# Input projection's column blocks in another order, gate blocks evicted through the sigmoid, gates prepared beside projection and attention

### What is the reference?

```python
qn, kn, vn, qh, zf, zb, ih, gh = split_cols(h @ w_in[l])           # latent tokens, blocks 0..7
qn_c, kn_c, vn_c, qh_c, zf_c, zb_c, ih_c, gh_c = split_cols(hc @ w_in[l])   # context tokens
na_o = neighbourhood_attention(qn, kn, vn, kn_c, vn_c, na_rpb[l])
def log_forget(z, lb):
    return jnp.log(lb_h + (1.0 - lb_h) * jax.nn.sigmoid(z))
def hgrn2_bidir(q, z_fwd, z_bwd, i, lb, s0_fwd, s0_bwd):
    lf_f, lf_b = log_forget(z_fwd, lb), log_forget(z_bwd, lb)
    o_f, s_f = gla_chunked(q, -jnp.expm1(lf_f), i, lf_f, s0_fwd)   # key = 1 - forget gate
    ...
# the context pass gives the two states, the latent pass starts from them
hg_o = rms_norm(o_hl, hg_norm) * jax.nn.sigmoid(gh)
mix = jnp.concatenate([na_o, hg_o], axis=-1) @ w_out[l]
```

### What does the change do?

The blocks are projected, and their weights loaded, in the order 3, 7, 4, 5, 6, 0, 1, 2. ScalarE evicts blocks 4, 5 and 7, latent and context, straight through the sigmoid. The context is normalised in its own buffer, and transposed after the second block instead of the first. The lower bound is computed ahead of the projection, and VectorE applies it to blocks 4 and 5 as they come. GpSimd makes the input gates of the first direction at the start of the attention, and ScalarE takes their logarithms in steps 8 to 11 of it; those of the second direction, whose buffers the attention's values occupy, follow the attention, with VectorE in GpSimd's place. TensorE waits for four logarithms before each direction's products, and all eight parts of the last modulation product come behind `decay`.

```diff
+        IN1_BLOCKS = (3, 7, 4, 5, 6, 0, 1, 2)
@@ PE
-            for c in range(8):
+            for n, c in enumerate(IN1_BLOCKS):
                 project("in1", c, range(4) if c in (1, 2, 4, 5, 6) else range(2), HALF)
-                if c < 4:
+                if n < 4:
...
-                if c == 0:
-                    normalised_T("ctx1", XN)
+                if n == 1:
+                    normalised_T("ctx1", CX)
                     transposed("ctx1")
...
-            for k in range(5):
-                modulation_part("mod2_0", 2, k, 4)
-            pe.wait_ge(log_forget_ready, tally.due(log_forget_ready, 8))
             for d in range(2):
+                pe.wait_ge(log_forget_ready, tally.due(log_forget_ready, 4))
                 for t in range(TT):
                     b = next_bank(("hgc", d, t))
...
-            for k in range(5, KT):
+            for k in range(KT):
                 modulation_part("mod2_0", 2, k, 4)
@@ DVE, projection
+            v.tensor_tensor(row("logit0"), row("logit0"), row("logit1"), ALU.subtract).then_inc(bound_in, 1)
...
+            def forgets(c):
+                for t, z_at in enumerate(forget_gates(c - 4)):
+                    z, tag = R(z_at, HALF), ("in1", c, t)
+                    v.wait_ge(bank_drained[bank_of(tag)], nth(tag))
+                    v.tensor_tensor(z, z, rest, ALU.mult).then_inc(vector_done, 1)
+                    v.wait_ge(vector_done, tally.gave(vector_done))
+                    v.tensor_tensor(z, z, bound, ALU.add).then_inc(forget_ready, 1)
+                    v.wait_ge(forget_ready, tally.gave(forget_ready))
+
+            for n, c in enumerate(IN1_BLOCKS):
+                for t in range(0 if c in (4, 5, 7) else TT):
...
+                elif n in (2, 3):
+                    forgets(c)
@@ DVE, behind the attention
-            for z_at, _k in GATES:
-                z = R(z_at, HALF)
-                v.wait_ge(sigmoid_ready, tally.due(sigmoid_ready))
-                v.tensor_tensor(z, z, oml, ALU.mult).then_inc(vector_done, 1)
-                v.wait_ge(vector_done, tally.gave(vector_done))
-                v.tensor_tensor(z, z, lb, ALU.add).then_inc(forget_ready, 1)
-                v.wait_ge(forget_ready, tally.gave(forget_ready))
+            for z_at, k_at in zip(forget_gates(1), input_gates(1)):
+                ins = v.tensor_scalar(R(k_at, HALF), R(z_at, HALF), -1.0, 1.0, ALU.mult, ALU.add)
+                ins.then_inc(second_input_gate_ready, 1)
+                v.wait_ge(second_input_gate_ready, tally.gave(second_input_gate_ready))
@@ ACT
+            for n, c in enumerate(IN1_BLOCKS):
+                for t in range(0 if c in (4, 5, 7) else 2, 4 if c in (1, 2, 4, 5, 6) else 2):
...
-                    ins = a.copy(R(PC + i * D + (t - 2) * HALF, HALF), result(tag))
+                    ins = a.activation(dst, result(tag), ACT.Sigmoid if c in (4, 5, 7) else ACT.Copy)
...
+            def first_log_forgets(i):
+                if 8 <= i < 12:
+                    a.wait_ge(input_gate_ready, tally.due(input_gate_ready))
+                    log_forget(forget_gates(0)[i - 8])
+
+            a.preload_act_table(ACT.Ln)
+            attention("na", WP, first_log_forgets)
+
+            for z_at in forget_gates(1):
+                a.wait_ge(second_input_gate_ready, tally.due(second_input_gate_ready))
+                log_forget(z_at)
             keep_rows("mod2_0", 0)
             keep_rows("mod2_0", 1)
-            a.activation(R(WP, HALF), R(WP, HALF), ACT.Sigmoid).then_inc(bound_ready, 1)
-            for z in groups:
-                a.activation(z, z, ACT.Sigmoid).then_inc(sigmoid_ready, 1)
...
-            for z in groups:
-                a.wait_ge(forget_ready, tally.due(forget_ready))
-                a.wait_ge(input_gate_ready, tally.due(input_gate_ready))
-                a.activation(z, z, ACT.Ln).then_inc(log_forget_ready, 1)
-                a.wait_ge(log_forget_ready, tally.gave(log_forget_ready))
@@ POOL
-            for z_at, k_at in GATES:
-                g.wait_ge(forget_ready, tally.due(forget_ready))
+            g.wait_ge(forget_ready, 4)
+            g.wait_ge(bank_filled[bank_of(("krT", 1))], nth(("krT", 1)))
+            for z_at, k_at in zip(forget_gates(0), input_gates(0)):
                 ins = g.tensor_tensor(R(k_at, HALF).rearrange("p (h e) -> p h e", h=4),
```

More of the change, by code:

```diff
@@ L208, in program @@
         bound_ready = semaphore("bound_ready")
-        sigmoid_ready = semaphore("sigmoid_ready")
         forget_ready = semaphore("forget_ready")
@@ L212, in program @@
         squares_ready = semaphore("squares_ready")
-        hgrn_gate = semaphore("hgrn_gate")
         affinity_exp = semaphore("affinity_exp")
@@ L227, in program @@
         input_gate_ready = semaphore("input_gate_ready")
+        second_input_gate_ready = semaphore("second_input_gate_ready")
         conf_var_in = semaphore("conf_var_in")
@@ L341, in program, with forget_gates, input_gates @@
         MIX2 = [[R(E0 + D + t * HALF, HALF), R(QB + t * HALF, HALF)] for t in range(TT)]
-        GATES = [(PC + (2 + d) * D + t * HALF, PC + (2 * d + t) * HALF) for d in range(2) for t in range(TT)]
-        GATES += [(PL + (4 + d) * D + t * HALF, PL + D + (2 * d + t) * HALF) for d in range(2) for t in range(TT)]
+        IN1_BLOCKS = (3, 7, 4, 5, 6, 0, 1, 2)
+        def forget_gates(d):
+            return [PL + (4 + d) * D + t * HALF for t in range(TT)] + [PC + (2 + d) * D + t * HALF for t in range(TT)]
+        def input_gates(d):
+            return [PL + D + (2 * d + t) * HALF for t in range(TT)] + [PC + (2 * d + t) * HALF for t in range(TT)]
         def mod_rows(tag, p):
@@ L605, in _ @@
             transposed("x1")
-            for c in range(8):
+            for n, c in enumerate(IN1_BLOCKS):
                 project("in1", c, range(4) if c in (1, 2, 4, 5, 6) else range(2), HALF)
-                if c < 4:
-                    for k in range(4 * (c % 2), 4 * (c % 2) + 4):
-                        modulation_part("mod1", 1 + c // 2, k, 7 - c // 2, "c1")
-                if c == 0:
-                    normalised_T("ctx1", XN)
+                if n < 4:
+                    for k in range(4 * (n % 2), 4 * (n % 2) + 4):
+                        modulation_part("mod1", 1 + n // 2, k, 7 - n // 2, "c1")
+                if n == 1:
+                    normalised_T("ctx1", CX)
                     transposed("ctx1")
-                elif c == 4:
+                elif n == 4:
                     modulation_cols("mod1", 1)
                     modulation_cols("mod1", 2)
-                elif c == 5:
+                elif n == 5:
                     modulation_gates("mod1")
-            pe.wait_ge(bank_drained[bank_of(("in1", 7, 1))], nth(("in1", 7, 1)))
-            pe.wait_ge(bank_drained[bank_of(("in1", 6, 3))], nth(("in1", 6, 3)))
+            pe.wait_ge(bank_drained[bank_of(("in1", 1, 1))], nth(("in1", 1, 1)))
+            pe.wait_ge(bank_drained[bank_of(("in1", 1, 3))], nth(("in1", 1, 3)))
             for t in range(TT):
@@ L1730, in _ @@
             v.wait_ge(ctx_loaded, 16 * tally.due(ctx_loaded))
[L1731 to L1735, removed]
+            normalise(R(CX, 2048).rearrange("p (t n) -> p t n", t=TT), CX)
+            v.tensor_tensor(row("logit0"), row("logit0"), row("logit1"), ALU.subtract).then_inc(bound_in, 1)
+            v.wait_ge(bound_in, tally.gave(bound_in))
+            bound, rest = row("logit0"), row("logit1")
+            def forgets(c):
[8 more added lines that the diff above has]
+                for t in range(0 if c in (4, 5, 7) else TT):
                     tag = ("in1", c, t)
@@ L1741, in _ @@
                     v.wait_ge(bank_drained[bank_of(tag)], nth(tag))
+                if n in (1, 3):
+                    modulation_rows("mod1", MB, 1 + n // 2)
+                if n == 1:
+                    modulated_T("ctx1", 16, 0, 1, XT, 512, 256)
+                    v.wait_ge(bound_ready, tally.due(bound_ready))
+                    v.tensor_scalar(rest, bound, -1.0, 1.0, ALU.mult, ALU.add).then_inc(vector_done, 1)
+                    v.wait_ge(vector_done, tally.gave(vector_done))
+                elif n in (2, 3):
+                    forgets(c)
+                elif n == 4:
+                    modulation_cols("mod1", 1, "g_pre1", "g_pre2", True)
+                    modulation_cols("mod1", 2, "g_pre1", "g_pre2", True)
+                elif n == 5:
+                    modulation_gates("mod1")
                 if c < 2:
@@ L1744, in _ @@
                         a = R(PL + c * D + t * HALF, HALF)
-                        ins = rope(a, const(f"cos{t}"), const(f"sin{t}"), NA_HEADS, R(PL + 7 * D, HALF),
+                        ins = rope(a, const(f"cos{t}"), const(f"sin{t}"), NA_HEADS, R(WP, HALF),
                                    R(WT + t * HALF, HALF) if c == 0 else None)
@@ L1826, in _, with readout @@
                     v.wait_ge(bank_drained[bank_of(("hgkv", i, d))], nth(("hgkv", i, d)))
```

(51 more changed lines are left out.)

### What did one profiled run look like?

The page is one execution under the profiler, slowest core; times in us unless marked ns, Lnnn a source line. Parts: engine busy times, 40 slices in busy tenths (PEclk is TensorE's granted clock), DMA queues, the critical chain, the costliest instruction groups (busy, mean ns, idle before and its releaser), DMA issues.

```text
span 2823.3 us, 36524 instructions
## 1 busy us (share of the span) xinstructions
PE 2173.8 (77%) x16244; PEld 1251.5 (44%) x16244; DVE 612.2 (22%) x1102; ACT 346.2 (12%) x644; POOL 103.7 (4%) x111
## 2 busy tenths in 40 slices
PE   5999786755566666677888855598987998967998
PEld 2344463312222232233445412264775873735873
DVE  1201653200111110121222200354431000721000
ACT  2001321000010000010101000122421000121000
POOL 0001100000000000001111100000300000100000
PEclk9999897999999999999999999897999999888999
DMA  8444712699999999999999999835513453303450
GB/s 337 172 172 172 261 56 80 282 422 424 425 425 421 422 423 416 421 407 424 424 424 424 424 424 425 332 106 183 176 31 108 157 207 102 102 20 96 156 202 22
DMA packets 158892, 755.76 MB, mean 268 GB/s; under 512 B 12233, under 2 KB 75721, under 8 KB 102033
## 3 DMA queue, kind: packets, MB, share of 16 engines
q1 hardware_dynamic: 158736, 753.44, 67.3%
HBM read 752.35 MB, written 1.05 MB: 267 GB/s over the span
## 4 chain that ended last, share of the span: by engine, by line
PE 51%; DMA 38%; DVE 5%; ACT 3%; issue 2%; POOL 0%; DVEq 0%; SPq 0%; ACTq 0%; POOLq 0%
DMA ring<-w_up_dram 15%; PE psum L561 11%; DMA ring<-w_gate_dram 11%; PE psum L504 10%; DMA ring<-w_down_dram 8%; PE psum L588 5%; DMA ring<-hyb_w_dram 3%; PE psum L1056 3%; PE psum L445 2%; PE psum L1425 2%; PE psum L424 2%; PE psum L1120 2%; PE psum L1164 2%; PE psum L1261 1%; PE psum L895 1%
## 5 line engine op out<-in xcount | busy, mean ns | idle before, releaser
L1056 PE MATMUL psum<-ring,arena 128*32 128x320 f32 x4096 | 360.4, 469 | 281.8 <-DMA ring<-w_up_dram 142.5
L561 PE MATMUL psum<-arena,ring 128*128 128x256 f32 x1408 | 308.7, 383 | 5.4 <-issue 5.4
L1056 PEld LDWEIGHTS psum<-ring,arena 128*32 128x32 f32 x4096 | 112.1, 111 | 441.6 <-DMA ring<-w_up_dram 174.7
L1120 PE MATMUL psum<-ring,arena 128*32 128x512 f32 x1344 | 212.9, 609 | 106.1 <-DMA ring<-w_down_dram 106.1
L561 PEld LDWEIGHTS psum<-arena,ring 128*128 128x128 f32 x1408 | 270.4, 192 | 43.6 <-issue 6.0
L504 PE MATMUL psum<-ring,arena 128*128 128x512 f32 x608 | 274.7, 614 | 13.1 <-ACT arena L2504 5.0
L504 PEld LDWEIGHTS psum<-ring,arena 128*128 128x128 f32 x608 | 119.1, 198 | 165.4 <-issue 165.4
L424 PE MATMUL psum<-consts,arena 128*128 128x128 f32 x550 | 100.7, 330 | 112.1 <-DVE arena L1575 71.5
L1120 PEld LDWEIGHTS psum<-ring,arena 128*32 128x32 f32 x1344 | 47.8, 110 | 246.6 <-DMA ring<-w_down_dram 171.1
L424 PEld LDWEIGHTS psum<-consts,arena 128*128 128x128 f32 x550 | 80.5, 179 | 166.6 <-DVE arena L1575 70.6
L588 PE MATMUL psum<-ring,arena 128*128 128x512 f32 x352 | 152.8, 597 | 0.0
(11 more groups left out here) (344 smaller groups left out, 1974.6 us busy)
## 6 DMA issues: line engine op xcount, KB each, us to landing
ring<-w_gate_dram SPq DMA_DIRECT2D x128, 1376.0 KB, 18.1
ring<-w_up_dram SPq DMA_DIRECT2D x128, 1376.0 KB, 18.1
ring<-w_down_dram SPq DMA_DIRECT2D x112, 1536.0 KB, 19.9
ring<-w_mod_dram SPq DMA_DIRECT2D x72, 1024.0 KB, 5.0
ring<-w_ffn_in_dram SPq DMA_DIRECT2D x88, 512.0 KB, 5.0
ring<-w_ffn_out_dram SPq DMA_DIRECT2D x14, 1536.0 KB, 6.6
ring<-w_in_dram SPq DMA_DIRECT2D x16, 1024.0 KB, 5.8
ring<-hyb_w_dram SPq DMA_DIRECT2D x10, 1024.0 KB, 16.8
```

What stands on the lines that cost most here:

```text
L561: ins = nc.tensor.matmul(b[:, i * 256:(i + 1) * 256], ws[k // 4][:, k % 4, u, i * P:(i + 1) * P], R(XT + k * 256, 256), start=(k == 0), st ...
L1056: ins = nc.tensor.matmul(banks[u][c][32 * j:32 * j + 32, 0:GMAIN], R(XST + k * HALF + e * CAP, CAP), w3[:, 64 * c:64 * c + 64, QGROUP * j: ...
L1120: ins = nc.tensor.matmul(ybanks[half][32 * c:32 * c + 32, :], stationary, w, start=((half, c) not in begun), stop=(unit >= 36), skip_group ...
```

### What were the times without the change?

| what | us |
|---|---|
| median of 3 runs | 2816.46 |
| the three runs | 2814.12, 2825.08, 2816.46 |
| span of the profiled execution (its own time; no other is recorded for it) | 2823.3 |
| TensorE busy (matmul) | 2173.8 |
| VectorE busy | 612.2 |
| ScalarE busy | 346.2 |
| GpSimd busy | 103.7 |

### What did the forecast say?

Only on-chip work was taken to set the end where the change acts, chiefly TensorE's wait until 352.56 us for ScalarE's eighth logarithm. Sum: 2816.5 - 22 - 2.5 + 1 = 2793 us, range 2786 to 2803.

### Did it help?

About level: a run takes 0.42% less time than it did.

| kernel | median us | runs (us) | profiled run, span |
|---|---|---|---|
| before | 2817.61 | 2814.12 to 2825.08, 5 runs | 2823.3 |
| changed | 2806.11 | 2801.89 to 2809.49, 5 runs | 2805.61, 2803.8 |

The ratio is 0.9958 with a 95% interval of 0.9942 to 0.9973: 11.5 us less by the medians, and 7.6 to 16.3 us of 2817.6 by the interval. A ratio is formed from all runs of both kernels and need not be the quotient of the two medians; the later kernels each had runs of the kernel before beside them, with medians of 2817.87 us and, for the new order alone, 2819.10 us. Forecast were 2793 us, that is 23.5 us less; the time lies above the range.

A forecast was written before the change was run, and what follows sets the result against it.

The forecast's parts named there:

- the eight modulation parts behind decay: Behind the attention: eight modulation parts instead of three cost 7.1 to 11.6 us, perhaps 1 us of it waiting for weights.
- hgs: Behind the modulation parts: hgs starts near 345.5 us instead of 367.52, 22 us less.
- The logarithms and the products of the second direction: Behind the attention: last logarithm ready near 330.5 us, then half of hgc and decay, some 6.5 us, to 337 us.
- The attention: First attention steps: four GpSimd operations beside them slow VectorE, put at 1 us more.
- The strongest way to the other side: Attention gate steps stall TensorE, ScalarE tables reload; with late projection weights over 25 us, 2820 us; slower by over 0.5%: 0.03.
- Before the attention: Projection: no wait for two evictions at the context's transposes, 1.5 us less; about 1 us less at the attention's start.
- The rest: Readout, output projection and DMA-bound experts shift as a whole, since their ring is full when they start.

### Why the forecast had the mechanism and missed the size

**What brought the 11.5 us.** A shorter chain of gate operations behind the attention. Neither the new order nor the gates prepared beside the attention brought it: the new order alone took 2816.64 us (ratio 0.9993), and the changed kernel with all input gates and logarithms moved behind the attention took 2806.47 us (0.9958), the same as the changed kernel. Between these two kernels lie the sigmoids and the lower bound, which are made inside the projection, but also the one-minus, which goes from GpSimd to VectorE, and TensorE's wait, which is for four logarithms per direction instead of for all eight; against these stands the cost of five modulation parts that move behind decay. No run separates the three. Before, sigmoid, bound, one-minus and logarithm of eight tiles held TensorE until 352.56 us, 25.9 us behind the attention's last product; afterwards its last logarithm is there at 331.0 us, 5.2 us behind it. In that stage of the kernel before, GpSimd's one-minus also slowed VectorE (start, length):

```profile
343.22 0.69 DVE L1773 TENSOR_TENSOR arena<-arena 128x512 f32<-128x512 f32 x1
343.32 1.70 POOL L2971 TENSOR_TENSOR arena<-consts,arena 128x512 f32<-128x512 f32 x1 [0.69 <-DVE arena L1775]
343.94 1.63 DVE L1775 TENSOR_TENSOR arena<-arena 128x512 f32<-128x512 f32 x1
```

The next tile starts at 345.61, so a tile takes 2.4 us; seven of the eight additions took 1.63 to 1.65 us, the first, without GpSimd, 0.69 us. With a one-minus of 0.43 us on VectorE and additions of 0.69 us a tile would take 1.8 to 1.9 us, and all eight 4 to 5 us less: an estimate from these rows of what the swap of engines alone may be worth. The divided wait would add up to half of hgc, 3.5 us, which could run before the last logarithm. By these estimates the sigmoids and the bound are a part of the gain and not the whole of it.

**Why it was 11.5 us and not 23.5 us: the eight modulation parts behind decay.** The forecast put them at 7.1 to 11.6 us "with perhaps 1 us of waiting for the last two parts' weights". It then set the product behind them, hgs, near 345.5 us, 8.5 us behind the 337 us at which it let them start: that takes 7.5 us for the parts, close to the lower end of its own range. This is the step that failed. The stretch took 12.9 us (339.08 to 352.01), 4.4 us more. TensorE was busy with the parts for 9.9 us, at a granted clock of 0.76, and for 3.0 us it stood still for the last part's weights: the ring has six slots, so the loads of the seventh and eighth part were issued at 341.07 and 342.7 us, behind the use of the first two, and the eighth part could begin 7.4 us after its issue. In two other kernels with all eight parts there this waiting was 2.2 and 2.5 us. hgs, the product with the decayed keys that follows, was forecast at its old length, with no reason given; it ran at a clock of 0.65 instead of 1.00 and took 5.7 us instead of 3.8.

With five parts put back into the time in which TensorE waits for the logarithms anyway, it was 18.9 us from the attention's end to hgs instead of 26.2, no part waited for its weights, and the kernel took 2794.93 us (ratio 0.9909). That lies in the forecast's range, but is reached by another layout: the change freed the path and put 5 of the 8 parts back onto it, where they had lain in idle time.

**The logarithms and the products of the second direction.** Forecast were the last logarithm at 330.5 us, 3.9 us behind the attention's last product, and 6.5 us for half of hgc and decay. Measured: the last logarithm 5.2 us behind that product, since a table load of 1.28 us stands ahead of the logarithms, which the forecast left out although the kernel before has one there too (at 338.02 us); and 8.0 us for the products (331.08 to 339.08), at a granted clock of 0.78. Of these 8.0 us the forecast could have had 7.1 us from the kernel before, where half of hgc took 3.5 us and decay 3.6 us. Both together are 2.9 us of the error.

**The attention.** The forecast gave 1 us to GpSimd slowing VectorE in the first steps. The attention took 3.1 us more, and the profiles show other reasons. About 1.5 us are the table loads: exponential and logarithm alternate in four steps and each time reload the table; with the four logarithms in one step the same eight steps took 28.3 instead of 29.7 us. The other 1.6 us are the clock: the first steps ran at 1.2 GHz, and for longer in this profile than in that of the kernel before. With the same instructions two of the other kernels ran them at 2.4 GHz and took 6.3 us less, so this part differs from execution to execution and cannot be put down to the change.

**The strongest way to the other side** named the table reloads. They did come, but at 1.5 us and not at 25 us; they run mostly in ScalarE's idle time, which in these steps was 2.7 us each in the kernel before. The Trainium skill would have it otherwise: "ScalarE: Activation LUTs", section "Table sets: the hidden batching unit", says that logarithm and exponential together need one load, because one set has both. This trace does not agree: each change between them has its own load, twelve from the end of the projection to the first exponentials behind the attention where before there were four, although the change loads the logarithm's table ahead of the attention. The measurement decides. The 1283 ns that the Trainium skill, "ScalarE: Activation LUTs", section "What ACT_TABLE_LOAD costs", states for one load agree with the 1.28 us here. The drain of about 1380 ns that it adds for each switch does not show: an exponential's last record ends at 306.96 us, the load starts at 306.98 and the logarithm at 308.28 us.

**Before the attention.** Forecast 2.5 us, measured 3.9 us in the profile pair and 2.5 to 3.4 us in the four other kernels with the new order. The mechanism named was right: VectorE's two evictions left the wait at the context's transposes, which came down from 6.2 to 5.3 us (1.5 us forecast). Of the 1 us forecast at the attention's start, a wait of 0.86 us for VectorE ahead of its transposes is gone. Another 1.5 us in this pair go with the clock, which the forecast did not name: the four-tile block behind the context's transposes took 30.6 us before and 29.1 us afterwards, its first 6.3 us at a granted clock of 0.52 and 0.77. Some 0.6 us stay open.

**The rest.** That the output projection and the experts shift as a whole was right: the output projection starts 13.9 us earlier, and the expert stage near 1600 us still runs 14.0 us ahead (a wait for `w_down` from 1596.46 us instead of 1610.44 us).

In sum, the forecast's 23.5 us less become 13.9 us in the pair of profiles: 7.3 us more up to hgs (4.4 for the parts, 2.9 for the logarithms and products), 1.9 us more in hgs, 2.1 us more in the attention than it gave, and 1.6 us back from the start of the attention and behind hgs. The 2.4 us between these 13.9 us and the 11.5 us of the medians stay open. The forecast took every duration at the clock of its rows; how much of the 7.3 us is the lower clock varies with the execution. With the same code behind the attention another execution, at a mean clock of 0.90 instead of 0.81, took 23.3 us in place of 26.2, still 4.4 us more than with the parts put back (clock 0.84).

### What carries over to other kernels?

When a wait is removed, look at what other work was hidden in it, and put that work into whatever wait is left: five modulation parts were free while TensorE waited and cost 4.4 to 7.3 us once they stood behind it. A run of products that each need a ring slot is loaded ahead only as far as the ring is long: here the seventh part's load was not issued before the first part was used. Work moved beside another stage is worth what it frees minus what it does there: four gates and logarithms beside the attention brought nothing over doing them behind it, where the products of the first half cover the logarithms of the second.

### What did the runs show of the hardware?

GpSimd does not slow every VectorE operation. Before, with both engines in SBUF:

```profile
332.88 0.69 DVE L1775 TENSOR_TENSOR arena<-arena 128x512 f32<-128x512 f32 x1
333.60 0.69 DVE L1773 TENSOR_TENSOR arena<-arena 128x512 f32<-128x512 f32 x1
...
333.72 1.72 POOL L2971 TENSOR_TENSOR arena<-consts,arena 128x512 f32<-128x512 f32 x1 [100.30 <-DVE arena L1775]
...
334.33 1.65 DVE L1775 TENSOR_TENSOR arena<-arena 128x512 f32<-128x512 f32 x1
```

VectorE's addition of two SBUF operands (L1775) took 0.69 us at 332.88, before GpSimd began, and 1.65 us at 334.33, where it started beside a running GpSimd operation and ended 0.54 us behind it. The multiplication at 333.60, which had started 0.12 us before GpSimd did, kept its 0.69 us. In the changed kernel, beside the four GpSimd operations at the attention's start:

```profile
259.66 5.29 POOL L2989 TENSOR_TENSOR arena<-consts,arena 128x512 f32<-128x512 f32 x4 [43.88 <-PE psum L429]
...
263.11 0.43 DVE L1670 TENSOR_TENSOR psum<-psum,arena 128x256 f32<-128x256 f32 x1 [13.18 <-PE psum L649]
```

here VectorE's addition reads PSUM and one SBUF operand and took 0.43 us, as it does where GpSimd is idle (at 312.29 us, for one). This agrees with the Trainium skill, "GPSIMD Engine Reference", section "Specifications", which names two SBUF inputs as a case of contention.

A switch of the ScalarE table cost 1.28 us and nothing beside it: the logarithm at 308.28 us follows its load of 306.98 us by 1.30 us, and the next load starts at 308.93 us.

The granted clock at the attention's start was 0.50 for 8 us and more in the changed kernel's profile and 1.00 throughout in the profiles of two other kernels with the same instructions up to there, each after a wait of TensorE for ScalarE's evictions of 2.39 us. One profile of each kernel is thus not enough to price such a stage to within 6 us; the later steps, at the full clock, took 29.72 us from the eighth to the last modulation part in both kernels with the logarithms spread over four steps and 28.23 us in both with none (the kernel before, and gates behind the attention).
